# Reordering the front end of a one-layer hybrid block: x in pieces, scaling inside the transposing matmul, rotary/dt columns after the first B/C group

## The edit

x is loaded in four pieces of 1024 columns; the first weight chunk follows it directly, ahead of the small vectors, some of which now come through ScalarE's queue. ScalarE squares the first half of each block and VectorE the second, and each block gets its own rstd. Instead of scaling x on VectorE and transposing it, TensorE multiplies x with a diagonal matrix `dg` that holds rstd. One ScalarE function table is loaded first. B and C of group 0 become the first four chunks ("bc"), 1024 wide; the rotary/dt chunks take the place of B and C in group 0. The dt evacuation, softplus (in three parts) and the cumulative sums move to later chunks of group 0. Number and size of the weight chunks stay as they were.

```diff
-    "kr": (4, 1),
+    "bc": (4, 1),
...
-    xn_tok = first("xn_tok", [P, 2, D_MODEL])
     sq_tok = first("sq_tok", [P, D_MODEL])
+    dg = first("dg", [P, 2, P])
...
+    def rope_dt(phase, it, c):
+
+        return phase == "ssm" and isinstance(it, int) and it == 0 and c < 4
...
-        if phase == "kr":
+        if phase == "bc":
+            return [w_in4[c][:, :, first:first + STATE] for first in (C_B, C_B + GROUPS * STATE)]
+        if rope_dt(phase, it, c):
...
-            sp.dma_start(x_tok[:, b, :], x_view[b]).then_inc(sem(f"x_in{b}"), 16)
-        sp.dma_start(cst[:, :], cst_in).then_inc(sem("cst_in"), 16)
-
-        vec = [(mix_norm_pre, 16, 0), (mix_norm_post, 16, 16), (ffn_norm_pre, 16, 32), (ffn_norm_post, 16, 48),
-               (ple_norm_pre, 16, 64), (ple_norm_post, 16, 80), (q_norm, 4, 96), (kv_norm, 4, 100)]
+            for i in range(2):
+                cols = slice(1024 * i, 1024 * i + 1024)
+                sp.dma_start(x_tok[:, b, cols], x_view[b][:, cols]).then_inc(sem(f"x_in{b}{i}"), 16)
+        for src, o in zip(source("bc", 0, 0), (0, STATE)):
+            sp.dma_start(raw[:, 0, :].rearrange("p (t n) -> p t n", t=4)[:, :, o:o + STATE], src) \
+                .then_inc(raw_in[0], 16)
+
+        vec = [(ffn_norm_pre, 16, 32), (ffn_norm_post, 16, 48), (ple_norm_pre, 16, 64), (ple_norm_post, 16, 80)]
...
-            if its == 1 or phase in TURNS:
-                for c_ in range(per):
+            if its == 1 or phase in TURNS or phase == "ssm":
+                for c_ in range(1 if phase == "bc" else 0, per):
                     load(0, c_)
...
+        def x_transposed(b, blk):
+            for k in range(2):
+                kt = 2 * b + k
+                last = T.matmul(bank(b)[:, k * SEQ + blk * P:k * SEQ + blk * P + P],
+                                x_tok[:, blk, kt * P:kt * P + P], dg[:, blk, :], start=True, stop=True,
+                                skip_group_check=True)
+            if blk:
+                last.then_inc(sem("xt_mm"), 1)
+
+        pe.wait_ge(sem("dg_ready"), 1)
+        for b in range(7):
+            x_transposed(b, 0)
         pe.wait_ge(sem("cst_in"), 16)
         pe.wait_ge(sem("rows_in"), 12 * 16)
         at_col = 0
             last = T.transpose(bank(7)[:, at_col:at_col + n], rows[0:n, i, :], cst[0:n, 0:n])
             at_col += n
         last.then_inc(sem("pv_mm"), 1)
-        for b in range(8):
-            if b == 0:
-                pe.wait_ge(sem("xn_ready"), 2)
-            if b == 7:
-                pe.wait_ge(sem("pv_ev"), 1)
-            for k in range(2):
-                for blk in range(2):
-                    kt = 2 * b + k
-                    last = T.transpose(bank(b)[:, k * SEQ + blk * P:k * SEQ + blk * P + P],
-                                       xn_tok[:, blk, kt * P:kt * P + P], ident)
-            last.then_inc(sem("xt_mm"), 1)
-
+        pe.wait_ge(sem("dg_ready"), 2)
+        for b in range(7):
+            x_transposed(b, 1)
+        pe.wait_ge(sem("pv_ev"), 1)
+        x_transposed(7, 0)
+        x_transposed(7, 1)
 
         for c_ in range(4):
-            begin("kr", 0, c_)
-            pe.wait_ge(sem("u_lo"), max(6, 4 * c_ + 4))
+            pe.wait_ge(sem("u_lo"), 4 * c_ + 4)
+            chunk("bc", 0, c_, (0, 1), u, range(4 * c_, 4 * c_ + 4), c_ == 0, c_ == 3)
+
+        def rope_dt_chunk(c_):
+
+            begin("ssm", 0, c_)
             wh, wl = ring(c_, 128)
             for j in range(4):
...
-                last = mm3(bank(0)[:, 0:SEQ], wh[:, j, :], wl[:, j, :], u[:, kt, 0, :], u[:, kt, 1, :],
+                last = mm3(bank(6)[:, 0:SEQ], wh[:, j, :], wl[:, j, :], u[:, kt, 0, :], u[:, kt, 1, :],
...
+        head_banks = ((6, 6), (4, 5), (2, 3), (0, 1), (2, 3))
+
         def ssm_group(it):
             head = isinstance(it, int)
             for c_ in range(20):
                 q, k = divmod(c_, 4)
-                banks = ((4, 5), (0, 1), (2, 3), (0, 1), (2, 3))[q]
+                banks = (head_banks if head else ((4, 5), (0, 1), (2, 3), (0, 1), (2, 3)))[q]
...
+                if head and q == 0:
+                    rope_dt_chunk(c_)
+                    continue
                 chunk("ssm", it, c_, banks, u, range(4 * k, 4 * k + 4), k == 0, k == 3)
-                if head and c_ == 0:
+                if head and c_ == 5:
                     dt_by_tokens()
-                if head and c_ == 11:
+                if head and c_ == 14:
...
+        S.preload_act_table_set("natural_log_exp_and_others")
+        act.dma_start(cst[:, :], cst_in).then_inc(sem("cst_in"), 16)
+        for v, n, at_row in ((mix_norm_pre, 16, 0), (mix_norm_post, 16, 16), (q_norm, 4, 96), (kv_norm, 4, 100)):
+            act.dma_start(rows[at_row:at_row + n, 0, :], v.rearrange("(t p) -> t p", p=P)) \
+                .then_inc(sem("rows_in"), 16)
...
-        for b in range(2):
-            act.wait_ge(sem(f"x_in{b}"), 16)
-            S.activation(sq_tok[:, :], x_tok[:, b, :], ACT.Square, accum_out=st0[:, b:b + 1]) \
+        def x_square(b):
+            act.wait_ge(sem(f"x_in{b}0"), 16)
+            if b:
+                act.wait_ge(sem("x_ssq"), 1)
+            S.activation(sq_tok[:, 0:1024], x_tok[:, b, 0:1024], ACT.Square, accum_out=st0[:, b, 0:1]) \
                 .then_inc(sem("x_ssq"), 1)
-            if b == 0:
-                act.wait_ge(sem("x_ssq"), 1)
-        rstd(st0[:, 2:4], st0[:, 4:6], "x", 1)
+
+        x_square(0)
+        rstd(st0[:, 0, 2:3], st0[:, 0, 3:4], "x", 1)
+        x_square(1)
+        rstd(st0[:, 1, 2:3], st0[:, 1, 3:4], "x", 2)
         act.wait_ge(sem("pv_ev"), 1)
         for b in range(8):
             act.wait_ge(sem("xt_mm"), b + 1)
...
                 kt = 2 * b + k
                 S.activation(u[:, kt, 0, :], bank(b)[:, k * SEQ:k * SEQ + SEQ], ACT.Identity,
                                  scale=pv_all[:, V_MIXPRE + kt:V_MIXPRE + kt + 1]).then_inc(sem("u_hi"), 1)
-            if b in (1, 3, 5, 6):
-                split("kr", 0, (1, 3, 5, 6).index(b))
-        group_end("kr", 0, 3)
-        S.activation(kr, bank(0)[:, 0:SEQ], ACT.Copy).then_inc(sem("kr_ev"), 1)
+            if b in (0, 2, 4, 6):
+                split("bc", 0, b // 2)
...
-            if c_ == 2:
+            if c_ == 7:
+                group_end("ssm", 0, 3)
+                S.activation(kr, bank(6)[:, 0:SEQ], ACT.Copy).then_inc(sem("kr_ev"), 1)
+            if c_ == 10:
                 act.wait_ge(sem("dt_xb"), 2)
...
-            if c_ == 15:
+            if c_ == 18:
...
-        dve.wait_ge(sem("x_ssq"), 2)
-        V.tensor_scalar(st0[:, 2:4], st0[:, 0:2], 1.0 / D_MODEL, EPS, ALU.mult, ALU.add).then_inc(sem("x_ms"), 1)
-        dve.wait_ge(sem("x_r0"), 1)
-        newton(st0[:, 2:4], st0[:, 4:6], st0[:, 6:8], None)
         for b in range(2):
-            V.tensor_scalar(xn_tok[:, b, :], x_tok[:, b, :], st0[:, 6 + b:7 + b], None, ALU.mult) \
-                .then_inc(sem("xn_ready"), 1)
+            dve.wait_ge(sem(f"x_in{b}1"), 16)
+            link(V.tensor_tensor_reduce(out=sq_tok[:, 1024:2048], in0=x_tok[:, b, 1024:2048],
+                                        in1=x_tok[:, b, 1024:2048], scale=1.0, scalar=EPS * D_MODEL,
+                                        op0=ALU.mult, op1=ALU.add, accum_out=st0[:, b, 1:2]))
+            dve.wait_ge(sem("x_ssq"), b + 1)
+            V.tensor_scalar(st0[:, b, 2:3], st0[:, b, 0:1], st0[:, b, 1:2], 1.0 / D_MODEL, ALU.add, ALU.mult) \
+                .then_inc(sem("x_ms"), 1)
+            dve.wait_ge(sem("x_r0"), b + 1)
+            newton(st0[:, b, 2:3], st0[:, b, 3:4], st0[:, b, 4:5], None)
+            if b == 0:
+                dve.wait_ge(sem("cst_in"), 16)
+            V.tensor_scalar(dg[:, b, :], ident, st0[:, b, 4:5], None, ALU.mult).then_inc(sem("dg_ready"), 1)
...
-            if b in (2, 4, 6, 7):
-                split("kr", 0, (2, 4, 6, 7).index(b))
+            if b in (0, 2, 4, 6):
+                split("bc", 0, b // 2)
...
-            if c_ == 1:
+            if c_ == 9:
                 prepare_dt()
-            if c_ == 4:
-                softplus()
+            if c_ == 12:
+                softplus_series()
+            if c_ == 13:
+                softplus_terms()
+            if c_ == 14:
+                softplus_end()
             ssm_main(0, c_)
-            if c_ == 15:
+            if c_ == 18:
```

More of the change, by code:

```diff
@@ L153, in build @@
     x_tok = first("x_tok", [P, 2, D_MODEL])
-    xn_tok = first("xn_tok", [P, 2, D_MODEL])
     sq_tok = first("sq_tok", [P, D_MODEL])
+    dg = first("dg", [P, 2, P])
     rows = first("rows", [P, 4, P])
     pv_all = first("pv_all", [P, V_ALL])
-    st0 = first("st0", [P, 8])
+    st0 = first("st0", [P, 2, 8])
     prep = region(G0 + 32 * 2048, G0 + 36 * 2048)
@@ L309, in build, with width @@
     FIRST_COLUMN = {"so": (4,), "at": (0, 2), "ao": (4,), "wo": (0,), "ff": (0, 4), "dn": (0,), "pg": (0,)}
-    def width(phase, c):
-        if phase == "kr":
+    def width(phase, it, c):
+        if rope_dt(phase, it, c):
```

(34 more changed lines are left out.)

## What the kernel has to compute

```python
def rms_norm(x, w):
    y = x * lax.rsqrt(jnp.mean(x * x, axis=-1, keepdims=True) + EPS)
    return y * w

u = rms_norm(h, mix_norm_pre)
proj = u @ w_in
c_q, c_kv, k_r, z, xbc, dt_raw, g_attn, g_ssm = split_cols(proj, IN_SPLITS)
attn = mla_branch(c_q, c_kv, k_r, cos, sin, q_norm, w_uq, kv_norm, w_ukv)
ssm = mamba2_branch(z, xbc, dt_raw, conv_w, conv_b, dt_bias, a_log, d_skip, ssm_norm)
# in mamba2_branch: conv + silu on x, B and C; dt = softplus(dt_raw + dt_bias);
# cum = cumsum(-dt * exp(a_log)); y = ((C B^T) * exp(cum_i - cum_j), causal) @ (x * dt); y *= silu(z)
mixed = sigmoid(g_attn) * (attn @ w_attn_o) + sigmoid(g_ssm) * (ssm @ w_ssm_o)
h = h + rms_norm(mixed @ w_out, mix_norm_post)
f = rms_norm(h, ffn_norm_pre)
h = h + rms_norm((silu(f @ w_gate) * (f @ w_up)) @ w_down, ffn_norm_post)
gate = sigmoid(rms_norm(h, ple_norm_pre) @ w_ple_gate)
h = h + rms_norm((p @ w_ple) * gate, ple_norm_post)
```

## Where the time went without the edit

| what | value |
|---|---|
| measured time, median of 3 | 2203.81 us |
| the profiled execution's own time (its span) | 2200.6 us |
| PE busy | 2142.3 us (97%) |
| DVE busy | 1326.8 us (60%) |
| ACT busy | 1079.6 us (49%) |
| chain that ended last | PE 94%, DVE 3%, ACT 2%, issue 1% |
| granted TensorE clock in every stretch from 0 to 300 us | 1.00 |
| whi by ACT, all widths | x712, mean 1039 ns |
| wlo by DVE, all widths | x712, mean 1203 ns |
| DMA of 512 KB of w_in, issue to landing | x208, median 3.9 us |
| PE busy in 0-10, 10-20, 20-30, 30-40 us | 0.00, 1.82, 9.05, 7.25 us |
| PE busy in 40-50, 50-60, 60-80, 80-110 us | 10.00, 10.00, 20.00, 30.00 us |

### One profiled run, no edit

The page is one execution under the profiler, slowest core; times in us unless marked ns, Lnnn a source line. Parts: engine busy times, 40 slices in busy tenths (PEclk is TensorE's granted clock), DMA queues, the critical chain, the costliest instruction groups (busy, mean ns, idle before and its releaser), DMA issues.

```text
span 2200.6 us, 41139 instructions
## 1 busy us (share of the span) xinstructions
PE 2142.3 (97%) x15526; PEld 2028.6 (92%) x15526; DVE 1326.8 (60%) x1894; ACT 1079.6 (49%) x1311; POOL 9.6 (0%) x21
## 2 busy tenths in 40 slices
PE   6999999999999999999999989999999999999997
PEld 5999999999999999999999978888888888888896
DVE  5577777777664444676545447666666664554655
ACT  5555555655554444344444446444444444444653
POOL 0000000000000000000000000000000000000000
PEclk9999999999999999999999999999999999999998
DMA  6756566656555555444666645666666665656452
GB/s 173 205 170 181 172 181 169 176 168 182 154 182 181 182 181 179 130 119 141 196 181 197 204 124 163 191 185 192 185 191 187 192 189 181 191 188 193 155 163 86
DMA packets 411132, 382.85 MB, mean 174 GB/s; under 512 B 25833, under 2 KB 407265, under 8 KB 409537
## 3 DMA queue, kind: packets, MB, share of 16 engines
q1 hardware_dynamic: 409296, 370.59, 56.2%
q0 software_dynamic: 1776, 11.44, 1.6%
HBM read 379.81 MB, written 2.16 MB: 174 GB/s over the span
## 4 chain that ended last, share of the span: by engine, by line
PE 94%; DVE 3%; ACT 2%; issue 1%; DMA 0%; SPq 0%; ACTq 0%; DVEq 0%
PE acc L444 22%; PE acc L424 18%; PE acc L426 18%; PE acc L425 18%; PE acc L446 11%; PE acc L705 1%; PE acc L777 1%; PE acc L532 1%; PE acc L538 1%; PE acc L543 1%; DVE wlo L1292 1%; PE acc L639 0%; PE acc L640 0%; ACT whi L898 0%; DMA x_tok<-x_in 0%
## 5 line engine op out<-in xcount | busy, mean ns | idle before, releaser
L1292 DVE TENSOR_TENSOR wlo<-raw,whi 128x1024 fp32r<-128x1024 f32 (+2 forms) x712 | 853.4, 1203 | 658.0 <-ACT whi L898 655.1
L898 ACT ACTIVATE whi<-raw 128x1024 fp32r<-128x1024 f32 (+2 forms) x712 | 735.3, 1039 | 661.3 <-PE acc L426 382.2
L424 PE MATMUL acc<-u,whi 128*128 128x256 f32 x2192 | 630.9, 288 | 6.2 <-DVE wlo L1292 5.4
L426 PE MATMUL acc<-u,wlo 128*128 128x256 f32 x2192 | 620.3, 283 | 0.0
L425 PE MATMUL acc<-u,whi 128*128 128x256 f32 x2192 | 620.1, 283 | 0.0
L444 PE MATMUL acc<-u,whi 128*128 128x512 f32 x1408 | 489.8, 394 | 0.0
L424 PEld LDWEIGHTS acc<-u,whi 128*128 128x128 f32 x2192 | 420.4, 192 | 9.3 <-DVE wlo L1292 6.2
L425 PEld LDWEIGHTS acc<-u,whi 128*128 128x128 f32 x2192 | 420.4, 192 | 1.2
L426 PEld LDWEIGHTS acc<-u,wlo 128*128 128x128 f32 x2192 | 420.2, 192 | 0.0
L446 PE MATMUL acc<-u,wlo 128*128 128x256 f32 x1408 | 390.2, 277 | 0.0
L444 PEld LDWEIGHTS acc<-u,whi 128*128 128x128 f32 x1408 | 264.3, 188 | 61.5
(11 more groups left out here) (275 smaller groups left out, 1604.4 us busy)
## 6 DMA issues: line engine op xcount, KB each, us to landing
raw<-w_in_in SPq DMA_DIRECT2D x208, 512.0 KB, 3.9
raw<-w_gate_in SPq DMA_DIRECT2D x88, 512.0 KB, 3.8
raw<-w_up_in SPq DMA_DIRECT2D x88, 512.0 KB, 4.4
raw<-w_ssm_o_in SPq DMA_DIRECT2D x64, 512.0 KB, 3.5
raw<-w_down_in SPq DMA_DIRECT2D x64, 512.0 KB, 3.5
raw<-w_in_in SPq DMA_DIRECT2D x64, 256.0 KB, 3.6
raw<-w_attn_o_in SPq DMA_DIRECT2D x32, 512.0 KB, 3.5
raw<-w_out_in SPq DMA_DIRECT2D x32, 512.0 KB, 3.5
```

Of the source, the lines that this page charges most:

```text
L424: T.matmul(o, wh, xh, start=start, stop=False, skip_group_check=True)
L426: return T.matmul(o, wl, xh, start=False, stop=stop, skip_group_check=True)
L898: S.activation(whi[:, slot, 0:w], raw[:, slot, 0:w], ACT.Copy).then_inc(sem("hi_ready"), 1)
L1292: V.tensor_tensor(wlo[:, slot, 0:w], raw[:, slot, 0:w], whi[:, slot, 0:w].bitcast(F32), ALU.subtract) \
```

## On the chip

About level: a run takes 0.35% less time than it did.

The changed kernel takes 2195.28 us (median of 5, 2194.72 to 2199.38) against 2203.89 us (median of 5, 2203.38 to 2207.54). The ratio is 0.9965, with a 95% interval of 0.9952 to 0.9977: 5 to 11 us faster. It is inside the predicted range, 0.3 us from its fast edge.

A forecast was written before the change was run, and what follows sets the result against it. The prediction took TensorE as the bound, so only the start of its unbroken stream could move: from 28.4 to 21.3 us, less 1.3 us for holes, 5.8 us saved. It forecast 2198.0 us, range 2195.0 to 2201.3.

The forecast's parts named there:

- Where an unbroken stream would have begun before, said 28.4 us: Kernel before: first weight matmul at 24.69 us plus 3.7 us waiting for wlo gives about 28.4 us.
- The first evacuation, said 14.5 us if x alone bounded it: First copy into u: without two 1.28 us table loads and the 2.49 us scaling pass, near 14.5 instead of 20.25 us.
- The first evacuation, said 17.2 us and bound by the rows: First copy into u: norm weight rows queue about 2 us behind a 512 KB chunk, transpose and copy take 1.5 us.
- From evacuation to first matmul, said 4.1 us: Start of weight stream: two pairs of u and one split, so it starts about 4 us after evacuation, at 21.3 us.
- The balance that the prediction drew: Weight stream: VectorE needs about 2.9 us per chunk, as much as TensorE, so few holes.
- Holes of 1.3 us by late narrow chunks: First x chunk: late rotary/dt chunks delay it, slot freed at about 32 us, landing takes 3.9 us; 1.3 us added.
- The sum: Whole front end: 28.4 - 21.3 - 1.3 = 5.8 us less.
- The dt path: Group 0: moves three chunks later, about 9 us, but stays hidden, as cumb landed at 80.7 and was used at 100.6 us.

## Afterwards

### Why the prediction was right, and which of its terms were off

In this part a hole is a stretch in which TensorE waits between its weight matmuls, and the first evacuation is ScalarE's first copy of transposed, scaled x out of TensorE's banks into `u`. The mark is the start of the first `cbm` on VectorE, the masked product of C and B of group 1, which lies behind the whole front end: it starts at 98.38 us in the kernel before and at 91.42 us in the changed one. There is one profile of each kernel, and marks of the same front end differ by up to 0.4 us between executions.

- **The main cause.** The prediction said that TensorE is the bound and that only the moment from which it runs without holes can move. That holds: the mark comes 6.96 us earlier and the distance stays until 1200 us. Of it 4.46 us are the cost of three holes behind the first weight matmul that are gone (73.69 us from there to the mark before, 69.23 us after), and 2.50 us are the first weight matmul's own move from 24.69 to 22.19 us. The larger part is the order of the chunks. With that order alone the kernel took 2197.74 us against 2205.74 us (ratio 0.9969), and the mark came 3.84 us earlier, although the weight stream began 0.65 us later: the waits of 3.7 us for wlo, 2.8 us of them between the narrow rotary/dt chunks and the first wide B/C chunk, were gone. The new norm front adds 3.12 us on top of it, by letting the first weight matmul start at 22.19 us instead of 25.34 us. With the norm front alone the kernel took 2202.4 us against 2205.74 us (ratio 0.9989).
- **Where an unbroken stream would have begun before, said 28.4 us.** Too small by 0.75 us: 22.19 + 6.96 = 29.15 us. The waits count only time in which PE is idle. Each of the three holes also has the last matmul running out (it takes 0.28 us, where the next one would have started after 0.12 us) and a slower first step (0.22 us instead of 0.12 us to the second matmul).
- **The first evacuation, said 14.5 us if x alone bounded it.** The three terms named for that, two table loads of 1.28 us and a scaling pass of 2.49 us, take 20.25 us only to 15.2 us. Nothing rests on it, since the rows were taken as the bound.
- **The first evacuation, said 17.2 us and bound by the rows.** It came at 18.31 us. The rows of the norm weights landed at 16.25 us, half a microsecond later than estimated. But TensorE was still in the products of x's first block with the diagonal until 17.2 us, at 0.21 us an instruction, half its later pace, and each product is two instructions. With the first weight chunk loaded behind the small vectors the rows landed at 14.29 us, and the evacuation still came at 18.06 us; with TensorE kept busy from 6.6 us on as well, it came at 15.69 us and the mark 2.61 us earlier than in the changed kernel. The prediction left out what the work moved to TensorE costs at a time when its clock is at the lower of its levels, 1.2 GHz. The Trainium skill ("TensorE: Matmul & The Clock Gate", "What's actually happening") says that the array runs at half its clock until the engine has been busy. This trace agrees, with 0.21 us and later 0.11 us between the same instructions.
- **From evacuation to first matmul, said 4.1 us.** It took 3.88 us (18.31 to 22.19 us). The balance that the prediction drew held as well: VectorE has 2.9 us of work for each chunk (two pairs of u and a split), TensorE has 2.9 us too, and there is no hole behind 22.19 us.
- **Holes of 1.3 us by late narrow chunks.** There were none. The slot for the first x chunk was freed at 32.6 us as forecast, but its data had landed by 36.3 us and was split by 38.6 us, before TensorE came to it.
- **The sum.** 5.8 us was forecast at this point, and 5.8 + 0.75 - 0.9 + 1.3 = 6.95 us is what the trace has: the 0.75 us of the holes, the first weight matmul 0.9 us later than the forecast 21.3 us, the 1.3 us of holes that didn't come. The late first matmul hid nearly half of the other two misses; that the sum is off by only 1.15 us is partly luck.
- **From 6.96 us to 8.6 us.** The medians differ by 8.6 us. The interval of 5 to 11 us holds the 7 us of the front end. Nothing in the two traces gains the other 1.6 us: behind the first residual the changed kernel's trace is the longer one, by 0.4 us there and 3.5 us in the down projection, which takes 245.2 or 248.7 us in the profiled executions. How often each of the two lengths comes moves a median of five; what sets them, and the 1.6 us with them, stayed open. The forecast was for 2198.0 us; by the front end alone it would have been 2196.9 us, and the measured 2195.28 us stayed in the range by 0.3 us.
- **The dt path.** It moved to later chunks without showing anywhere, as forecast: neither the changed kernel nor the one with the order alone has a wait of PE between its first weight matmul and 110 us. In the changed kernel `cumb` landed at 82.9 us and was first used at 93.7 us. (In the kernel before it landed at 81.1 us, and not at 80.7 us.)

### What to carry to other kernels

Where one engine is busy for the rest of the program, measure a front end by a mark behind it in the trace, not by the total: here the mark is good to about 0.4 us and the total to a few microseconds. From a fixed point inside the front end to the mark (here the first weight matmul) it was good to 0.03 us between kernels with the same holes and clock. Put the wide chunks first and the narrow ones where the ring is full, and count a hole from start to start. Work that was moved to TensorE ahead of its main stream was paid at its slow clock here (0.21 us an instruction instead of 0.11 us), and a gap of two to three microseconds behind it can cost the clock a second time; in the profiled execution that hid 1.5 us of the norm front's gain when the old order was kept.

### What the runs showed of the hardware that was not expected

- **The same hole can cost a different amount.** In the kernel before, a hole of 2.75 us was followed by a granted clock of 1.00. With the norm front moved ahead of it, another hole of 2.75 us was followed by half the clock for 3.4 us, from 0.6 us after its end. Filling the hole with unused matmuls gave 1.48 us back. When early matmuls left TensorE waiting 2.0 us for the rows, the stretch behind it had 0.55 granted. The Trainium skill ("TensorE: Matmul & The Clock Gate", "HAM oscillation — how this bites in real kernels") describes kernels whose waits for DMA bring the clock down again and again. Here it took one such wait at the start, with the 0.55 as its number. Why one hole of 2.75 us lowers the clock and the other doesn't is not shown; each was seen in one execution.
- **The clock doesn't rise at a fixed distance from the first work.** In four kernels with the new norm front and no early matmuls TensorE began at 11.0 to 11.2 us, and the clock rose at 17.19, 16.75, 15.89 and 15.14 us. The earlier it rose, the earlier the first block's products ended: at 17.2, 16.9, 16.6 and 16.3 us. For the last two, whose kernels are the same up to 26 us, this is the whole difference of 0.37 us in the first weight matmul.
- **The granted clock isn't recorded before its first change.** The rows for 11 to 17 us show 1.00 while TensorE ran 13 and 16 instructions in 3 us, against 28 later. The count of instructions tells the clock there. The 1.00 of the kernel before is to be read the same way: its record begins at 23.14 us, and its transposes from 19.04 us until then are 0.21 us apart.
- **x in pieces landed later, and the first block is on the chain.** The first block of x was complete at 8.13 us, against 5.68 us when it came as one block, and the second at 12.5 us, against 10.8 us. With x in pieces some small vectors came through ScalarE's queue at the same time; which of the two is the cause was not tested. The later second block cost little, as TensorE was busy with the first one. But the first block heads the chain to the first product at 11.07 us; what its 2.45 us cost was not measured.
- **A stage that nobody touched has two lengths.** The down projection took 245.2 us in four of the eight profiles and 248.7 us in the other four, with a mean matmul of 392 or 398 ns at a full granted clock. The difference is no single stall. In the short form 16 of the 128x512 matmuls, with the work between them, take 5.65 us in the first eighth of the stage and 5.55 us behind it; in the long form it is 5.55 us in the first eighth and 5.65 us behind it. What chooses the form stayed open.
